# Three linear-attention mixers: turns with other products, head-wise state operations, and first outputs copied by ScalarE

## The edit

In the first mixer two products against fixed matrices become transposes; wT and its copy go; the state is applied to the keys during the levels (KS), scaled by VectorE (`seen`) and subtracted from the values by GpSimd (`rest`), so that one product gives the new values. In all three mixers a block's first output is copied by ScalarE instead of added by VectorE into a cleared tile; the state update is one fused operation per head; with zero states (P) what multiplies them is left out. In the third mixer the differences of the last level go: the exponentials take the reference as their bias, a head at a time. Two dot products move from the first mixer's turns to a later stage.

```diff
-        TURN_DOTS = (0, 0, 8, 12)
+        TURN_DOTS = (0, 0, 6, 12)
-        DOTS_AT = {"rtp": 44, "rt": 3, "rto": 12, "hgp": 4}
+        DOTS_AT = {"rtp": 44, "rt": 3, "rto": 14, "hgp": 4}
+        def first_visit(n, d, s):
+            return n < len(SET_BLOCKS[s]) // 2 or (n, d) == (0, 0)
# TensorE, first mixer (dn_gates, dn_keys, dn_inverse)
-    last = mm(U["ps"][0][:, h * P:(h + 1) * P], U["rep"][:, h, :], C[f"valid{d}"], start=True, stop=True)
+    last = nc.tensor.transpose(U["ps"][0][:, h * P:(h + 1) * P], U["rep"][:, h, :], C["ident"])
...
-    last = mm(U["ps"][1][:, h * P:(h + 1) * P], U["brep"][:, h, :], C["ident"], start=True, stop=True)
+    last = nc.tensor.transpose(U["ps"][1][:, h * P:(h + 1) * P], U["brep"][:, h, :], C["ident"])
...
+    if lv == 2 and s == "S":
+        for d in DIRS:
+            U = DNU[d]
+            w(dn.dve, ("khat", d, n))
+            for h in range(H):
+                last = mm(U["ps"][3][:, h * P:(h + 1) * P], U["kst"][:, h, :], heads(states[:, 0, d, :])[:, h, :], start=True, stop=True)
+            dn.pe.mark(last, ("KS", d, n))
...
-    w(dn.dve, ("kbe", d, n))
-    for h in range(H):
-        last = mm(B[0][:, h * P:(h + 1) * P], U["kbe"][:, h, :], U["XT"][:, h, :], start=True, stop=True)
-    dn.pe.mark(last, ("wT", d, n))
...
-    mm(B[1][:, h * P:(h + 1) * P], U["XT"][:, h, :], U["vb"][:, h, :], start=True, stop=False)
-    last = mm(B[1][:, h * P:(h + 1) * P], U["nwT"][:, h, :], heads(states[:, 0, d, :])[:, h, :], start=False, stop=True)
+    w(dn.pool, ("vb" if s == "P" else "rest", d, n))
+    for h in range(H):
+        last = mm(U["ps"][1][:, h * P:(h + 1) * P], U["XT"][:, h, :], U["vb"][:, h, :], start=True, stop=True)
# ScalarE: first outputs (all three mixers); last level of the third mixer
+    def first_output(st, n):
+        for d in DIRS:
+            if first_visit(n, d, s):
+                w(st.pe, ("O", d, n))
+                st.act.mark(fn(heads(block_of(OACC, n, d, s)), heads(ps[4 * d + 2][:, :]), ACT.Copy), ("O", d, n))
...
+    if lv == LEVELS - 1:
+        ...
+        w(hg.pe, ("A", lv - 4, d, n))
+        for side in (0, 1):
+            query = (side == 1) == (d == 0)
+            cols = slice(HALF * side, HALF * side + HALF)
+            for h in range(H):
+                last = fn(hg_pairs(l, s, d)[:, lv % 4, h, cols], G[:, h, cols], ACT.Exp, scale=1.0 if query else -1.0,
+                          bias=ref[:, h:h + 1] if query else G[:, h, at:at + 1])
# VectorE
-    dnp.dve.mark(v.memset(OACC[:, 0:nb, :], 0.0), "ozero")     # also in rtp and hgp
...
-    st.dve.mark(tt(o, o, heads(B[2][:, :]), ALU.add), ("O", d, n))
+    if not first_visit(n, d, s):
+        w(st.act, ("O",) + before_visit(n, d, s))
+        st.dve.mark(tt(o, o, heads(B[2][:, :]), ALU.add), ("O", d, n))
...
-    st.dve.mark(tt(S, S, bc_last(decay, P), ALU.mult), ("Sd", d, n))
-    w(st.dve, ("Sd", d, n))
-    st.dve.mark(tt(S, S, heads(B[3][:, :]), ALU.add), ("S", d, n))
+    if s == "P":
+        st.dve.mark(v.tensor_copy(S, heads(B[3][:, :])), ("S", d, n))
+        return
+    for h in range(H):
+        last = stt(S[:, h, :], S[:, h, :], decay[:, h:h + 1], heads(B[3][:, :])[:, h, :], ALU.mult, ALU.add)
+        st.dve.mark(last, ("S", d, n) if h == H - 1 else ("S", d, n, h))
...
-    dn.dve.mark(tt(U["kbe"], heads(U["ps"][3][:, :]), bc_last(dn_scalar("bEg", n, d, s), P), ALU.mult), ("kbe", d, n))
+    if lv == 3 and s == "S":
+        ...
+        dn.dve.mark(tt(U["seen"], heads(U["ps"][3][:, :]), bc_last(dn_scalar("bEg", n, d, s), P), ALU.mult), ("seen", d, n))
...
     def differences(n, lv):        # third mixer
+        if lv == LEVELS - 1:
+            return
-    hg.dve.mark(v.tensor_copy(U["eGt"], U["eG"][:, :, edge:edge + 1].rearrange("p h a -> p (h a)")), ("eGt", d, n))
# GpSimd, first mixer, ahead of it four of the turn's row gathers in the last two turns
+    w(dn.dve, ("seen", d, n))
+    dn.pool.mark(g_.tensor_tensor(U["vb"], U["vb"], U["seen"], ALU.subtract), ("rest", d, n))
```

More of the change, by code:

```diff
@@ L263, in trunk_program @@
         layer_done = sem("layer_done")
-        ctx_zeroed = sem("ctx_zeroed")
         dot_done = sem("dot_done")
@@ L685, in block_cols, with before_visit, summed @@
             return slice(b * P, (b + 1) * P)
+        def first_visit(n, d, s):
+            return n < len(SET_BLOCKS[s]) // 2 or (n, d) == (0, 0)
+        def before_visit(n, d, s):
+            return 1 - d, len(SET_BLOCKS[s]) - 1 - n
+        def summed(st, n, d, s):
+            marks = st.act if first_visit(n, d, s) else st.dve
+            return marks.sem, marks.value(("O", d, n))
         def block_of(tile, n, d, s):
@@ L760, in trunk_program @@
             u = {x: view(spare.pop(0), H, P) for x in ("kst", "AT", "eG", "GD", "aux")}
-            u |= {"khat": u["kst"], "qg": u["eG"], "khT": u["GD"], "ps": ps[4 * d:4 * d + 4], "eGt": small[:, 300 + 4 * d:304 + 4 * d]}
+            u |= {"khat": u["kst"], "qg": u["eG"], "khT": u["GD"], "ps": ps[4 * d:4 * d + 4], "eGt": small[:, 300 + 4 * d:304 + 4 * d], "ref": small[:, 308 + 4 * d:312 + 4 * d]}
             HGU.append(u)
@@ L1006, in dn_keys @@
                         if n:
-                            w(dn.dve, ("O", d, n - 1))
+                            pe.wait_ge(*summed(dn, n - 1, d, s))
                         for h in range(H):
@@ L1091, in dn_tail @@
                         w(dn.act, ("vnew", d, n))
-                        w(dn.dve, ("qg", d, n))
+                        w(dn.dve, ("AT", d, n) if s == "P" else ("qg", d, n))
                         w(dn.dve, ("khat", d, n))
@@ L1099, in output @@
                     for h in range(H):
-                        mm(B[2][:, h * P:(h + 1) * P], U["AT"][:, h, :], v[:, h, :], start=True, stop=False)
-                        last = mm(B[2][:, h * P:(h + 1) * P], U["qg"][:, h, :], heads(states[:, m, d, :])[:, h, :], start=False, stop=True)
+                        last = mm(B[2][:, h * P:(h + 1) * P], U["AT"][:, h, :], v[:, h, :], start=True, stop=s == "P")
+                        if s == "S":
+                            last = mm(B[2][:, h * P:(h + 1) * P], U["qg"][:, h, :], heads(states[:, m, d, :])[:, h, :], start=False, stop=True)
                     st.pe.mark(last, ("O", d, n))
@@ L1112, in out_and_state @@
                     update(st, U, d, n, v)
-                if s == "P":
-                    pe.wait_ge(ctx_zeroed, 1)
-                else:
+                if s == "S":
                     pe.wait_ge(states_loaded, 96)
@@ L1169, in rt_tail @@
                         w(rt.dve, ("khat", d, n))
-                        w(rt.pool, ("qg", d, n))
+                        if s == "S":
+                            w(rt.pool, ("qg", d, n))
                         if n:
+                            pe.wait_ge(*summed(rt, n - 1, d, s))
                             w(rt.dve, ("S", d, n - 1))
@@ L1235, in hg_turn @@
                                 w(hg.dve, ("khT", d, n))
+                                if n:
+                                    pe.wait_ge(*summed(hg, n - 1, d, s))
                                 for h in range(H):
@@ L1246, in hg_turn @@
                         w(hg.dve, ("AT", LEVELS - 1, d, n))
-                        w(hg.dve, ("qg", d, n))
+                        if s == "S":
+                            w(hg.dve, ("qg", d, n))
                         output(hg, HGU[d], 2, d, n, heads(block_of(VTOK, n, d, s)))
@@ L1516, in dn_gates @@
                     for d in DIRS:
-                        dn.act.mark(fn(DNU[d]["rep"], bc_last(dn_scalar("g", n, d, s), P), ACT.Copy), ("rep", d, n))
+                        if n:
+                            w(dn.pool, ("rest", d, n - 1))
+                        dn.act.mark(fn(DNU[d]["rep"], bc_last(dn_scalar("gc", n, d, s), P), ACT.Copy), ("rep", d, n))
                 def dn_keys(n):
@@ L1521, in dn_keys @@
                         dn.act.mark(fn(DNU[d]["kst"], QK[:, H:2 * H, block_cols(n, d, s)], ACT.Copy), ("kst", d, n))
+                    if n:
+                        first_output(dn, n - 1)
                     for d in DIRS:
+                        if s == "P":
+                            continue
                         w(dn.dve, ("GRm", d, n))
@@ L1563, in mixer @@
                         dn_keys(n + 1)
+                first_output(dn, nb - 1)
                 dn.join(act)
@@ L1582, in mixer @@
                     rtp.act.mark(fn(RT["DT"][:, d, h, :], C[f"rel{d}"], ACT.Exp, scale=rt_lg[:, dh:dh + 1]), ("DT", dh))
-                    rtp.act.mark(fn(RT["qdec"][:, d, h, :], C[f"posq{d}"], ACT.Exp, scale=rt_lg[:, dh:dh + 1]), ("qdec", dh))
+                    if s == "S":
+                        rtp.act.mark(fn(RT["qdec"][:, d, h, :], C[f"posq{d}"], ACT.Exp, scale=rt_lg[:, dh:dh + 1]), ("qdec", dh))
                     rtp.act.mark(fn(rt_kdec[:, dh:dh + 1], C[f"posk{d}"], ACT.Exp, scale=rt_lg[:, dh:dh + 1]), ("kdec", dh))
```

(63 more changed lines are left out.)

17 lines of the change are left out of this document (3 added, 14 removed).

## The program it belongs to

```python
# first mixer (gated delta rule), a chunk
u = solve(a_mat, v * beta);  w = solve(a_mat, k * beta * exp(gc))   # unit lower triangular
v_new = u - w @ s
o = (q * exp(gc)) @ s + (q @ k.T * decay) @ v_new
s = s * exp(g_last) + (k * exp(g_last - gc)).T @ v_new
# second mixer (retention): the same with a fixed decay per head, and v for v_new
# third mixer (HGRN2): a decay per element of the head
rel = exp(where(tri, G[i] - G[j], -inf));  attn = einsum('ik,jk,ijk->ij', q, k, rel)
o = attn @ v + (q * exp(G)) @ s
s = s * exp(G_last) + (k * exp(G_last - G)).T @ v
# both directions are added: outs[0] + outs[1]
```

## Where the time went without the edit

| what | value |
|---|---|
| median of 3 runs | 6369.12 us (6356.46 to 6376.48) |
| profiled execution, its time / its span | 6375.07 us / 6373.3 us |
| TensorE (PE) busy | 4533.3 us (71%) |
| VectorE (DVE) busy | 4297.5 us (67%) |
| GpSimd (POOL) busy | 3223.9 us (51%) |
| ScalarE (ACT) busy | 1383.5 us (22%) |
| chain that ended last, by engine | PE 43%, POOL 18%, DVE 16%, DMA 9%, issue 8%, ACT 4% |
| granted TensorE clock, mean | 0.859 |

### Profiler output for the unedited kernel

The page is one execution under the profiler, slowest core; times in us unless marked ns, Lnnn a source line. Parts: engine busy times, 40 slices in busy tenths (PEclk is TensorE's granted clock), DMA queues, the critical chain, the costliest instruction groups (busy, mean ns, idle before and its releaser), DMA issues.

```text
span 6373.3 us, 56154 instructions
## 1 busy us (share of the span) xinstructions
PE 4533.3 (71%) x18943; PEld 2907.6 (46%) x18943; DVE 4297.5 (67%) x8613; ACT 1383.5 (22%) x2712; POOL 3223.9 (51%) x2860
## 2 busy tenths in 40 slices
PE   5888898988676629073577889989777594644628
PEld 3665865447453324031247748645656442221203
DVE  3236767667797686887533377678778768878672
ACT  4324321420101112010144253215200021111101
POOL 0010134326577777777720101343476776777775
PEclk8989999999888869586789999999888797777859
DMA  4353055539899999999962520554598999999998
GB/s 161 136 212 126 26 166 206 184 121 395 303 356 376 356 348 387 357 388 392 413 255 104 203 92 28 176 205 148 222 362 324 355 393 329 379 383 404 367 399 326
DMA packets 559867, 1731.03 MB, mean 272 GB/s; under 512 B 49114, under 2 KB 61552, under 8 KB 559400
## 3 DMA queue, kind: packets, MB, share of 16 engines
q0 software_dynamic: 368640, 1342.34, 55.5%
q1 hardware_dynamic: 190942, 385.09, 16.7%
HBM read 1713.52 MB, written 16.35 MB: 271 GB/s over the span
## 4 chain that ended last, share of the span: by engine, by line
PE 43%; POOL 18%; DVE 16%; DMA 9%; issue 8%; ACT 4%; SPq 0%; DVEq 0%; ACTq 0%; POOLq 0%
PE ps L1350 17%; POOL arena L2534 7%; PE ps L910 5%; POOL states L2534 5%; POOL slab L2534 3%; DVE arena L1988 3%; PE ps L885 3%; PE ps L919 2%; DMA arena<-in_peer_v,peer_idxs 2%; PE ps L1052 2%; PE ps L1269 2%; DMA states<-in_peer_v,peer_idxs 2%; DMA arena<-in_peer_u,peer_idxs 2%; PE ps L1064 1%; POOL hT L2534 1%
## 5 line engine op out<-in xcount | busy, mean ns | idle before, releaser
L2534 POOL DMA_INDIRECT arena<-in_peer_u,peer_idxs x614 | 743.3, 1211 | 521.9 <-DVE arena L1988 335.2
L1988 DVE CUSTOM_DVE_ANT_0 arena<-arena 128x1024 f32<-128x1024 f32 x614 | 748.2, 1226 | 115.0 <-DMA arena<-in_peer_u,peer_idxs 110.1
L2534 POOL DMA_INDIRECT arena<-in_peer_v,peer_idxs x522 | 569.7, 1091 | 324.6 <-DVE arena L2008 135.0
L1350 PE MATMUL ps<-states,arena 128*128 128x512 f32 x1008 | 459.8, 605 | 222.1 <-ACT arena L1718 211.2
L910 PE MATMUL ps<-hT,slab 128*128 128x512 f32 (+1 forms) x2048 | 590.8, 450 | 23.4 <-DVE arena L2282 11.6
L1350 PE MATMUL ps<-arena 128*128 128x512 f32 x1176 | 523.8, 594 | 7.3 <-DMA arena<-in_peer_v,peer_idxs 6.3
L2534 POOL DMA_INDIRECT states<-in_peer_v,peer_idxs x390 | 446.0, 1144 | 158.3 <-issue 85.2
L1718 ACT ACTIVATE arena<-consts,arena 128x128 f32<-128x128 f32 x768 | 302.4, 401 | 977.2 <-PE ps L1350 973.8
L1350 PE MATMUL ps<-slab,arena 128*128 128x512 f32 x552 | 247.5, 603 | 357.8 <-ACT arena L1718 355.8
L1269 PE MATMUL ps<-hT,slab 128*128 128x256 f32 (+1 forms) x2304 | 463.2, 356 | 21.3 <-DMA slab<-in_w_in 18.3
L2534 POOL DMA_INDIRECT states<-in_peer_u,peer_idxs x306 | 382.0, 1248 | 161.8 <-issue 76.9
(11 more groups left out here) (312 smaller groups left out, 9079.9 us busy)
## 6 DMA issues: line engine op xcount, KB each, us to landing
slab<-in_w_in SPq DMA_DIRECT2D x88, 2048.0 KB, 10.0
slab<-in_ada_w SPq DMA_DIRECT2D x23, 2048.0 KB, 8.0
arena<-in_w_branch SPq DMA_DIRECT2D x36, 1024.0 KB, 19.7
slab<-in_w_out SPq DMA_DIRECT2D x12, 2048.0 KB, 17.1
slab<-in_peer_wq SPq DMA_DIRECT2D x12, 2048.0 KB, 18.8
arena<-mod_scratch SPq DMA_DIRECT2D x30, 512.0 KB, 10.6
arena<-in_peer_u,peer_idxs POOLq DMA_INDIRECT x614, 6.3
arena<-in_peer_v,peer_idxs POOLq DMA_INDIRECT x522, 6.3
```

The costliest lines, as they stand in the source:

```text
L1350: last = mm(ps[4 + half][:, :], diag[i % DIAGS], row(e, 1, j)[:, 512 * half:512 * half + 512], start=(i == 0), stop=(j == PE_SLOTS[-1]))
L1988: v.tensor_tensor_reduce(out=row(e, 0, j), in0=row(e, 0, j), in1=h_block(e), scale=1.0, scalar=0.0, op0=ALU.mult, op1=ALU.add, accum_out=p ...
L2534: g_.indirect_dma_start(out=row(e, table, j), out_offset=None, in_=(u_rows, v_rows)[table], in_offset=bass.IndirectOffsetOnAxis(ap=PKU["id ...
```

## Forecast, written ahead of the run

TensorE was taken to bind the first mixer's middle sample turns, VectorE the third mixer's second-layer turns. Savings of 29 + 7 + 18 + 3 = 57 us gave 6312 us, range 6272 to 6350.

## Timing with the edit

The kernel now needs 1.1% less time.

| | before | after |
|---|---|---|
| median of 8 runs | 6369.15 us (6356.46 to 6381.0) | 6302.02 us (6284.79 to 6337.65) |
| ratio | | 0.9891, 95% interval 0.9866 to 0.9916 |
| span of the profiled execution | 6373.3 us | 6317.0 us |

The forecast was 6312 us, 6272 to 6350. The first part of the page after (busy us, share of the span, instructions) shows 60.5 us less TensorE time and 80.8 us less VectorE time in the whole; busy time does not say where the span lost anything.

A forecast was written before the change was run, and what follows sets the result against it.

The forecast's parts named there:

- Sample turns of the first mixer: First mixer, eight sample turns: 32 fewer TensorE instructions a turn at 0.112 us, 3.6 us a turn, 29 us in all.
- the stretch read for the forecast: A middle sample turn of the first mixer, where TensorE was said to bind: 56.95 of 60 us busy.
- Context turns of the first mixer: First mixer, two context turns: about 64 fewer instructions each, 14 us for both, half counted for nearby waits for weights.
- Third mixer: Third mixer's turns: about 3 us less VectorE work a turn, half counted in the first layer, 18 us over both layers.
- VectorE binds: Third mixer, second layer: VectorE was said to set the pace, busy 135.58 of 144 us over four turns.
- Second mixer and clearing: Second mixer and the dropped clearing of the output: together 3 us saved.
- The forecast way to a slower kernel: Exponentials delay VectorE 4.8 us in ten turns, new values await GpSimd: about 6400 us; slower given 0.05.

## Looking back

### Why the prediction was right, and where its terms were not

The kernel took 6302.02 us, 0.9891 (0.9866 to 0.9916) of the time before, where 6312 us was forecast. The main cause is the first mixer. Its turns lost 37.6 of the 64.3 us that the mixers' stages lost in the traces, and with its new products alone, put into the old kernel, they lost 26.0 us and the kernel took 0.9961 (0.9938 to 0.9985) of its time. It is the stage lengths that show this, not that ratio: with nothing but the two transposes the kernel took 0.9965 (0.9942 to 0.9989) of its time, with 1.8 us in the first mixer's turns, and what shortened the rest stays open. The terms of the sum, one by one:

- **Sample turns of the first mixer, 29 us forecast at 0.112 us for each of 32 instructions a turn; 24.8 us measured, of which 18.4 come from the products.** The direction held, and so did the price where nothing is waited for behind the removed instructions: with the products alone, the stretch from the last level to the first output lost 40 instructions (the product behind the removed weights, half of the new-value products, and the first of the two new transposes, of the gate) and fell from 8.11 to 3.62 us in a third turn, 0.112 us each. It failed at the second of the new transposes, of beta: behind it TensorE waits for VectorE's steps at the start of the turn, and that wait grew by the time saved (1.54 to 2.46 us). Behind the longer wait the granted clock fell from 1.00 to a mean of 0.56 for the next instructions, in seven of eight turns, which ate most of what the gate's transposes had saved. So the two transposes alone shortened eight sample turns by 1.5 us in all, where 14.3 us were counted (128 instructions). TensorE was busy 95% of the stretch read for the forecast, but of the 15.0 us that it idled in the first layer's four turns, 6.6 stood in that wait.
- **What made up for part of it was not in the sum.** In the third turn VectorE waited 2.52 us for the first gathered expert row, in the middle of the levels. The product of keys and state, which the sum counted as 1.8 us of cost, now runs while that row lands. With the products alone its own level grew by those 1.8 us, and the level behind fell from 9.45 and 9.78 us to 5.71 and 5.65 us in the two layers: 7.9 us.
- **Context turns of the first mixer, 7 us forecast; 12.9 us measured.** Half was taken off for awaited weights, wrongly: the products gave 7.6 us and the left-out zero-state terms 4.8. The zero-state terms of all three mixers cost 14.4 us when they were put back alone, and the forecast had no term of that name for the second and third mixer. In the third mixer's context turn of the second layer, with one block in flight, the steps hardly overlapped: 4.83 us went with 5.46 us of the three engines' work. In the first layer's, which holds products of modulation weights too, none of it showed (54.89 us with the terms, 55.56 without).
- **Third mixer, 18 us forecast; 16.7 us measured, for other reasons.** "VectorE binds" was read from 135.58 busy of 144 us. Putting the last level's differences back made VectorE 4.26 us busier and left the second layer's sample turns as long (140.30 against 140.47 us). In the changed kernel VectorE waits 3.5 us for the narrow exponentials that replaced them: 64 of 338 ns follow each other where 16 of 412 ns did. So that edit was an even trade in the second layer's sample turns; in the first layer's, which took 213 to 227 us in the eight traces, no trade of this size can be read. Of the 16.7 us, 10.1 lie in the context turns (4.2 of them zero-state terms), and the 6.6 in the sample turns came partly with the outputs and state updates, which cost 2.2 us in the second layer when put back; the rest was not taken apart.
- **Second mixer and clearing, 3 us forecast; 19.6 us measured.** Its sample turns lost 8.8 us, and 8.1 of them return with the old output additions and state updates. Its context stages lost 10.8 us, of which the zero-state terms are 5.5; 4.9 were also lost with the first mixer's products alone, where nothing of that stage had changed, so that part is not shown to be a gain of these edits.
- **The moved dot products were not priced at all.** They gave 4.9 us to the first mixer and took 10.2 us behind the second, where VectorE waits for row gathers: with the two dot products back and all else changed the kernel took 6294.40 us, 0.9874 (0.9845 to 0.9904) of before. The gain over the change is within the spread of the whole times and clear only in the stages.

So 57 us against 67 came from a sum whose terms erred both ways, and that it came so near is in part luck: the transposes of beta were priced although a wait stands behind them, two gains (the covered gather, the zero-state terms of the second and third mixer) and one loss (the dots) were missing, and the second mixer's outputs were sized too small. The forecast way to a slower kernel, new values that wait for GpSimd and exponentials that delay VectorE by 4.8 us a turn, did not occur: the new values wait for VectorE (3.0 us in four turns) and never for GpSimd, and VectorE's delay by the exponentials (3.5 us in four turns) is less than the 4.26 us that the differences had cost.

The Trainium skill's page "ScalarE: Activation LUTs", section "What ACT_TABLE_LOAD costs", gives an activation whose bias is a column in memory about 280 ns and 0.833 ns an element. By that rule 64 elements take an estimated 333 ns; the trace agrees, with 338 ns.

### What to carry to other kernels

Price an instruction that is removed by what its engine does next. In front of a wait for another engine it was worth nothing here, however busy the engine, and where the engine went straight on it was worth its full 0.112 us. A product that is added in front of a wait can earn more than it costs. A part of the work with a single block in flight can pay for nearly every step of every engine: in one such turn 5.46 us of work left out saved 4.83 us. When the whole time varies by more than the parts under study, cut the traces at the same instruction and compare stages.

### What the runs showed of the hardware

At equal instruction counts TensorE lost more by a longer wait than the wait itself: after 1.54 us without work 16 transposes took 2.14 us at a granted clock of 1.00, and after 2.46 us they took 3.45 us, in a stretch at a mean of 0.56, so mostly at the lower level of 1.2 GHz. The length of the wait alone did not decide it. After waits of 2.45 us or more the clock fell in seven of eight turns with the transposes alone and stayed at 1.00 in the eighth, and after 2.37 us or more it fell in three of eight turns of the changed kernel; what else it hangs on stays open. A shorter operation was not cheaper in proportion: an exponential over 64 columns with its bias from memory took 338 ns, one over 256 columns without 419 ns; a fused multiply and add over 128 columns took 341 ns, so four of them (1.36 us) are little cheaper than the two operations over 512 columns that they replace (1.60 us).
